# The mixer of a hybrid decoder block, worked in two halves of the tokens instead of in two stages over all of them

## Chip, cores and metric

One Trainium2 chip, eight cores. Each core computes one of the eight sequences of the batch, with the same program and the same weights; no core talks to another. The metric is the device time of the slowest core in microseconds (us); lower is better.

## What is computed

For one sequence of 2048 tokens and width 1024, with 16 learned meta tokens in front, one layer:

```
xn = rms_norm(h, pre_mix_norm)
b_gate, c_gate, h_a, glu_val, glu_gate = split(xn @ w_in)      # each 512 wide
y_a = b_gate * causal_conv3(c_gate * h_a)                      # short convolution group
g   = glu_val * sigmoid(glu_gate)                              # gated linear unit
z   = causal_conv31(g) + bias
y_b = silu(layer_norm(z))                                      # over the 512 channels
h   = h + rms_norm(concat(y_a, y_b) @ w_out)
h   = h + rms_norm(swiglu(rms_norm(h)))                        # w_gate, w_up: 1024 x 2816, w_down back
out = h[16:]
```

Both convolutions are causal and per channel.

## The kernel before

Channels lie on partitions in the mixer, tokens on partitions in the rest. Tokens go in four groups of 512 (`tg`), channels of each group of heads in four chunks of 128 (`cc`); a **unit** is one chunk of one group, so each of the two head groups has 16 units. Every engine has its own hand-written order of instructions, tied to the others by semaphores; nothing is scheduled by a planner.

**Input tiles.** x comes in 16 tiles of 128 tokens (`load_x`, L296, on SP's queue) into eight slots that lie in the memory of `y`. ScalarE squares and sums a tile (`x_sq`, L618) and forms the inverse root with Ln and Exp (`x_rs`, L624 and L627); VectorE scales it (`x_norm`, L809); TensorE transposes it (`x_tr`, L376); VectorE copies it to `xnT` (`x_copy`, L819). The first four tiles are prepared ahead of everything, the next four are begun at GLU unit 1, four more at unit 4 and the last four at unit 8 (`X_AT`).

**GLU stage**, 16 units. For each, TensorE makes value and gate (`glu_v`, `glu_g`, through `proj`, L369, 8 matmuls each), ScalarE the sigmoid (L641), VectorE the product g (L835). SP writes g to DRAM (L316) and reads it back four times shifted (`read_g`, L327, four DMAs) into `g4mem`; three units later (`AHEAD`) TensorE does the long convolution of that unit (`conv`, L433, 32 matmuls), ScalarE adds the bias and squares (L651, L658), VectorE adds up the sums for the layer norm. The read of unit m is issued only behind the write of unit m+1.

**Short convolution stage**, 16 units in the order of the chunks, all four token groups of one chunk after another. TensorE makes c and h (`ch`), ScalarE copies c (L686), VectorE multiplies (L897), ScalarE and VectorE do the three taps (L713, L929, L932), TensorE makes b (bank 4 or 5) and VectorE the product `y` (L949). The weights come through the ring `wring` of six slots on GpSimd's queue (L226), three chunks for each `cc`. The last three long convolutions (13, 14, 15) stand at the start of this stage. The layer norm is spread over it: `ln_sums`, `ln_std`, `ln_var` for the four token groups in units 1 to 4, then 16 pieces (`ln_apply` on VectorE, L918 and L921; `ln_silu` on ScalarE, L705), by

```
def ln_pieces(m):
    return range(max(0, (m - 4) * 16 // 12), max(0, (m - 3) * 16 // 12))
```

so one or two pieces in a unit, two in the last one.

**Output projection.** TensorE multiplies tile by tile (L546, 16 matmuls each) into three pairs of banks; ScalarE squares (L747), VectorE forms the normed result (`post_norm`, L992). TensorE's fourth tile waits for the first one's `post_norm`, which stands on VectorE behind all of the mixer's work. Then come the gate and up projections and the down projection, two halves of the tokens each (L369, L590).

Of the kernel before, what the change touches and what calls it, by code (L numbers as in the profile page):

```python
# [12 lines left out]
S = 2048  # L13
# [12 lines left out]
NWR = 6  # L26
# [9 lines left out]
def build_nc():  # L36
# [48 lines left out]
    y = sb(mixl, "y", [128, 8, S], BF16)  # L85
# [9 lines left out]
    zsr = sb(m1, "zsr", [128, NG, 512], F32, R)  # L95
    zzr = sb(m1, "zzr", [128, NG, 512], F32, R)
# [9 lines left out]
    ystage = y[:, :, :].rearrange("p k t -> p (k t)").bitcast(F32).rearrange("p (s d) -> p s d", s=NXS)  # L106
    junk_x = zb[:, 0, 3 * 512:].bitcast(BF16)
    xn_x = [xn[0][:, :], xn[1][:, :], zb[:, 1, 3 * 512:].bitcast(BF16), zb[:, 2, 3 * 512:].bitcast(BF16)]
# [5 lines left out]
    g4f = g4mem[:, :].bitcast(F32)  # L114
    mean_v = [g4f[:, t * 512:(t + 1) * 512] for t in range(NG)]
    rstd_v = [g4f[:, (4 + t) * 512:(5 + t) * 512] for t in range(NG)]
# [56 lines left out]
    s_var, s_rstd, s_ca, s_cah, s_ya = sem("s_var"), sem("s_rstd"), sem("s_ca"), sem("s_cah"), sem("s_ya")  # L173
    s_tap1, s_tap0 = sem("s_tap1"), sem("s_tap0")
# [7 lines left out]
    for cc in range(4):  # L182
        chunks.append((w_in_d[4 + cc], s_bc, 5 * cc + 5))
        chunks.append((w_in_d[8 + cc], s_bh, 5 * cc + 5))
        chunks.append((w_in_d[cc], s_bb, 4 * cc + 4))
# [3 lines left out]
    C_A, C_F = 0, 12  # L189
# [16 lines left out]

    def adds(m):
        return 3 * (m // 4) + m % 4


    X_AT = {1: 1, 2: 4, 3: 8}

    def ln_pieces(m):

        return range(max(0, (m - 4) * 16 // 12), max(0, (m - 3) * 16 // 12))
# [5 lines left out]
    def pool_prog(pool):  # L221
# [39 lines left out]
        for n in range(C_F + NWR):  # L261
            if n < NWR:

                pool.wait_ge(s_bg, 8 + n + 1)
            load_chunk(n)
            if n in (6, 8, 10, 11):

                hh = (6, 8, 10, 11).index(n)
# [23 lines left out]
    def sp_prog(sp):  # L292
        def load_x(i):
            if i >= NXS:
                sp.wait_ge(s_xn, i - NXS + 2)
            sp.dma_start(out=ystage[:, i % NXS, :], in_=x_d[i * 128:(i + 1) * 128, :]).then_inc(d_x[i % NXS], 16)  # L296
# [69 lines left out]
    def pe_prog(pe):  # L366
# [20 lines left out]
        def x_tr(n):  # L387
            pe.wait_ge(s_xn, n + 1)
            if n >= 2:
# [3 lines left out]
            else:  # L393
                transpose_tile(banks[4 + n % 2], xn_x[(n - 1) % 4], 128, s_xtr)
# [6 lines left out]
        def glu_v(m):  # L401
            if m >= 2:
# [5 lines left out]
        def glu_g(m):  # L408
            if m >= 2:
# [27 lines left out]
        for m in range(NU):  # L437
            cc, tg = m % 4, m // 4
            if cc == 0:
                pe.wait_ge(s_xT, 4 * tg + 5)  # L440
            if tg == 0:
                pe.wait_ge(d_wb[2 * cc], 16)
                glu_meta(cc, 0, s_bvm)
            glu_v(m)
            if tg == 0:
                pe.wait_ge(d_wb[2 * cc + 1], 16)
                glu_meta(cc, 1, s_bgm)
            glu_g(m)
            for t in range(1, NG):
                if m == X_AT[t] + 2:  # L450
                    x_tr(4 * t + 1)
                    x_tr(4 * t + 2)
                if m == X_AT[t] + 3 and t >= 2:
                    x_tr(4 * t + 3)
                    x_tr(4 * t + 4)
            if m >= AHEAD:
                conv(m - AHEAD)
            if m == X_AT[1] + 2:
                x_tr(7)
                x_tr(8)  # L460


        def ch(cc, t):
            n = 5 * cc + t
            col0, ncol = (0, NMETA) if t == 0 else (NMETA + (t - 1) * 512, 512)
            if n >= 2:
                pe.wait_ge(s_cact, n - 1)
            else:
                pe.wait_ge(s_glu, 15 + n)
            proj(banks[n % 2], wring[(C_A + 3 * cc) % NWR], xnT, col0, ncol, s_bc)  # L470
            if n >= 2:
                pe.wait_ge(s_ca, n - 1)
            else:
                pe.wait_ge(s_sig, 15 + n)
            proj(banks[2 + n % 2], wring[(C_A + 3 * cc + 1) % NWR], xnT, col0, ncol, s_bh)


        def ln_sums(tg):
            if tg == 0:
                pe.wait_ge(s_onesr, 1)  # L480
                pe.wait_ge(s_zb, 16)
                pe.wait_ge(s_sq, 16)
# [3 lines left out]
            pe.matmul(banks[6][:, :], ones_f[:, :].bitcast(F32R), zsr[:, tg, :].bitcast(F32R), start=True,  # L486
# [4 lines left out]
            pe.matmul(banks[7][:, :], ones_f[:, :].bitcast(F32R), zzr[:, tg, :].bitcast(F32R), start=True,  # L491
# [3 lines left out]
        def ch_unit(m):  # L495
            cc, tg = m // NG, m % NG
            if tg == 0:
                chunk_landed(pe, C_A + 3 * cc)
                chunk_landed(pe, C_A + 3 * cc + 1)
                ch(cc, 0)  # L500
            if m == 0:
                conv(13)
            ch(cc, tg + 1)

        ch_unit(0)
        conv(14)
        for cc in range(4):
            for tg in range(NG):
# [570 lines left out]
```

## Time and profile before

| what | value |
|---|---|
| time, median of 3 runs | 738.53 us (736.4 to 738.7) |
| profiled execution, its own time | 738.31 us |
| span of its slowest core (core 1) | 736.7 us |
| spans of the eight cores | 731.3 to 736.7 us |
| TensorE busy | 705.7 us, 96% of the span |
| VectorE, ScalarE, GpSimd busy | 286.2, 235.4, 95.9 us |
| granted TensorE clock | 0.996 to 0.999 |
| first projection to first output tile | 20.88 to 214.30 us |

The span is the time from a core's first to its last instruction in the profile; some 1.6 us of the execution's time lie around it. "Busy" of TensorE counts matmuls in flight. A time in brackets behind a row of the timeline is how long the engine stood idle before it, and what released it.

### The profile page before, as it was taken

How to read it: one execution, taken by the hardware profiler on the slowest of the kernel's cores; microseconds unless marked ns; L12 is line 12 of the kernel's file. 1: busy time of each engine (PE TensorE's matmuls, PEld its weight loads, DVE VectorE, ACT ScalarE, POOL GpSimd, SP SyncE). 2: the span in 40 equal slices, each digit the busy share in tenths (PEclk: the TensorE clock that was granted, in tenths of full speed). 3: DMA queues.
4: the chain of work that ended last, by engine and by line, in shares of the span. 5: the costliest groups of instructions: out<-in, count | busy, mean ns of one | idle time of the engine just before them, and what ended most of it. 6: DMA issues, size and time to landing. Idle time of an engine off the chain costs nothing.

```text
span 736.7 us, 11140 instructions; the slowest of 8 cores (731.3 to 736.7 us)
## 1 busy us (share of the span) xinstructions
PE 705.7 (96%) x3860; PEld 324.6 (44%) x3860; DVE 286.2 (39%) x487; ACT 235.4 (32%) x483; POOL 95.9 (13%) x171
## 2 busy tenths in 40 slices
PE   3989988999999999999999999999999999999996
PEld 2444443444444544444444444444444444444442
DVE  4256532479885872121121154432121121113332
ACT  5555533465346652111111142212111111112111
POOL 3400000001002332221221100000111111000000
PEclk9999999999999999999999999999999999999999
DMA  8997787155225999887764552213544544301111
GB/s 205 204 214 178 162 162 165 38 100 100 44 44 103 210 152 191 138 116 118 112 104 74 85 102 79 75 63 87 84 70 75 85 69 75 58 1 58 57 58 57
DMA packets 47128, 76.87 MB, mean 104 GB/s; under 512 B 12881, under 2 KB 23249, under 8 KB 47074
## 3 DMA queue, kind: packets, MB, share of 16 engines
q0 software_dynamic: 21600, 44.57, 38.1%
q1 hardware_dynamic: 25474, 31.59, 15.9%
q8 instruction: 32, 0.52, 0.3%
q14 instruction: 22, 0.18, 0.1%
HBM read 99.70 MB, written 10.53 MB: 150 GB/s over the span
## 4 chain that ended last, share of the span: by engine, by line
PE 86%; DMA 6%; DVE 2%; issue 2%; ACT 2%; SPq 1%; DVEq 0%; ACTq 0%
PE bank L369 57%; PE bank L590 21%; PE bank L546 6%; DMA sb_g4mem<-gd 3%; DMA sb_y<-x 3%; PE bank L433 2%; SPq L327 1%; PE bank L376 1%; DMA gd<-sb_gt 1%; DVE sb_zb L809 1%; DVE sb_gt L835 0%; ACT sb_zb L618 0%; DVE sb_sq L918 0%; ACT sb_tmpA L641 0%; PE bank L417 0%
## 5 line engine op out<-in xcount | busy, mean ns | idle before, releaser
L369 PE MATMUL bank<-sb_xn2T,sb_wr 128*128 128x512 bf16 x1408 | 304.2, 379 | 0.0
L369 PEld LDWEIGHTS bank<-sb_xn2T,sb_wr 128*128 128x128 bf16 x1408 | 137.8, 98 | 166.1
L1021 DVE TENSOR_TENSOR sb_actb<-bank,sb_sring 128x512 bf16<-128x512 f32 x88 | 60.9, 692 | 238.1 <-PE bank L369 236.8
L590 PE MATMUL bank<-sb_w_down,sb_actb 128*128 128x512 bf16 x704 | 152.3, 379 | 0.0
L776 ACT ACTIVATE sb_sring<-bank 128x512 f32<-128x512 f32 x88 | 52.6, 597 | 243.1 <-PE bank L369 243.1
L590 PEld LDWEIGHTS bank<-sb_w_down,sb_actb 128*128 128x128 bf16 x704 | 68.9, 98 | 83.0
L369 PE MATMUL bank<-sb_xnT,sb_wr 128*128 128x512 bf16 (+1 forms) x448 | 85.9, 349 | 0.0
L369 PE MATMUL bank<-sb_xnT,sb_w_out 128*128 128x512 bf16 x256 | 60.3, 387 | 1.1 <-DVE sb_xnT L819 1.1
L369 PEld LDWEIGHTS bank<-sb_xnT,sb_wr 128*128 128x128 bf16 x448 | 38.6, 97 | 46.5 <-issue 3.1
L226 POOL DMA_DIRECT2D sb_wr<-w_gate x44 | 23.2, 528 | 273.5 <-PE bank L369 273.5
L546 PE MATMUL bank<-sb_w_out,sb_y 128*128 128x512 bf16 x256 | 56.9, 379 | 1.4 <-DVE sb_h L992 1.4
L747 ACT ACTIVATE sb_sq_junk<-bank 128x512 bf16<-128x512 f32 x32 | 19.1, 597 | 107.9 <-PE bank L590 107.9
L369 PEld LDWEIGHTS bank<-sb_xnT,sb_w_out 128*128 128x128 bf16 x256 | 23.8, 99 | 32.3 <-issue 7.5
L546 PEld LDWEIGHTS bank<-sb_w_out,sb_y 128*128 128x128 bf16 x256 | 24.7, 98 | 29.9 <-issue 1.8
L433 PE MATMUL bank<-sb_g4mem,sb_w 128*32 128x512 bf16 x512 | 30.6, 380 | 7.6 <-DMA sb_g4mem<-gd 7.6
L964 DVE TENSOR_TENSOR sb_t_tok<-bank,sb_gain_b 128x512 f32<-128x512 f32 x32 | 22.0, 687 | 28.8 <-ACT sb_sq_junk L747 28.8
L226 POOL DMA_DIRECT2D sb_wr<-w_up x44 | 23.2, 528 | 65.6 <-PE bank L369 65.6
L971 DVE TENSOR_TENSOR sb_stats<-sb_stats 128x1 f32<-128x1 f32 x16 | 2.5, 159 | 60.9 <-ACT sb_sq_junk L747 60.9
L226 POOL DMA_DIRECT2D sb_wr<-w_in x12 | 6.4, 534 | 141.2 <-PE bank L369 140.9
L980 DVE SCALAR_TENSOR_TENSOR sb_h<-sb_t_tok,sb_stats,sb_h 128x512 f32<-128x512 f32 x32 | 22.6, 749 | 2.8 <-DVE sb_stats L975 2.8
L992 DVE SCALAR_TENSOR_TENSOR sb_h<-bank,sb_stats,sb_gain_b 128x512 f32<-128x512 f32 x32 | 22.6, 747 | 1.7
L433 PEld LDWEIGHTS bank<-sb_g4mem,sb_w 128*32 128x32 bf16 x512 | 12.9, 96 | 22.6 <-issue 12.4
(93 smaller groups left out, 443.9 us busy)
## 6 DMA issues: line engine op xcount, KB each, us to landing
sb_wr<-w_gate POOLq DMA_DIRECT2D x44, 256.0 KB, 3.5
sb_wr<-w_up POOLq DMA_DIRECT2D x44, 256.0 KB, 4.3
sb_g4mem<-gd SPq DMA_DIRECT2D x64, 135.0 KB, 4.3
sb_y<-x SPq DMA_DIRECT2D x16, 512.0 KB, 7.9
sb_h<-x POOLq DMA_DIRECT2D x16, 512.0 KB, 8.2
out<-sb_h SPq DMA_DIRECT2D x15, 512.0 KB, 2.6
sb_w_down<-w_down POOLq DMA_DIRECT2D x22, 256.0 KB, 7.2
sb_wr<-w_in POOLq DMA_DIRECT2D x12, 256.0 KB, 4.8
```

The source lines that it names most:

```text
L226: pool.dma_start(out=wring[n % NWR][:, :, :].rearrange("p k e -> p (k e)"), in_=chunks[n][0]).then_inc(d_w[n % NWR], 16)
L327: sp.dma_start(out=g4[m % NRG][32 * s4:32 * s4 + 32, :, :], in_=gd[cc, :, u0:u0 + G4W].rearrange("(q c) u -> c q u", q=4)).then_inc(d_g4[m ...
L369: mm = pe.matmul(bank[:, 0:ncol], w[:, k, :], src[:, k, col0:col0 + ncol], start=(k == 0), stop=(k == KD - 1))
L433: mm = pe.matmul(banks[6 + m % 2][32 * q:32 * q + 32, :], w4[:, 4 * cc + q, k, :], g4[m % NRG][:, q, 4 * k:4 * k + 512], start=(k == 0), s ...
L546: mm = pe.matmul(banks[2 * (i % 3) + dh][:, :], y[:, k, i * 128:(i + 1) * 128], w_out[:, k, dh * 512:(dh + 1) * 512], start=(k == 0), stop ...
L590: mm = pe.matmul(banks[bank_d(g) + dh][:, :], actb[:, f, j * 128:(j + 1) * 128], w_down[:, f, dh * 512:(dh + 1) * 512], start=(f == 0), st ...
L747: act.activation(out=dst[:, dh * 512:(dh + 1) * 512], in_=banks[bank0 + dh][:, :], func=AF.Square, accum_out=scol(SH + 2 * i + dh)).then_i ...
L776: act.activation(out=sring[n % 2][:, :], in_=bank_a(n)[:, :], func=AF.Silu).then_inc(s_silu, 1)
L964: dve.tensor_tensor(out=t1_tok[:, cols], in0=banks[bank0 + dh][:, :], in1=gain_b[:, cols], op=ALU.mult).then_inc(s_post, 1)
L980: dve.scalar_tensor_tensor(out=h[:, i, cols], in0=t1_tok[:, cols], scalar=scol(G_RS + i), in1=h[:, i, cols], op0=ALU.mult, op1=ALU.add).th ...
L992: dve.scalar_tensor_tensor(out=dst[:, dh * 512:(dh + 1) * 512], in0=banks[bank0 + dh][:, :], scalar=scol(RS + i), in1=gain_b[:, dh * 512:( ...
L1021: dve.tensor_tensor(out=actb[:, f, t2 * 512:(t2 + 1) * 512], in0=bank_u(n)[:, :], in1=sring[n % 2][:, :], op=ALU.mult).then_inc(s_act, 1)
```

## The change

The mixer is now done in two halves of 1024 tokens: GLU units 0 to 7, short convolution units 0 to 7, GLU units 8 to 15, short convolution units 8 to 15.

- Short units go in pairs (two token groups of one chunk, `ua`), so the weights of that group are loaded twice: 24 chunks in place of 12 through the same ring. The first six are asked for from GLU unit 4 on, the fourth to sixth together behind unit 7's gate. The w_out loads move to chunks 18 to 23.
- x's tiles 8 to 15 are loaded on SP's queue behind the g reads of units 6 and 7 and behind long convolution 5. They use four slots only (`xslot`), so tiles 12 to 15 wait for the `x_norm` of tiles 8 to 11. Those are squared, normalised and transposed in short units 1 to 7 of the first half, and are copied by ScalarE instead of VectorE. Tiles 12 to 15 are squared in GLU units 8 and 9, normalised in 9 and 10, transposed in 10 and 11, copied by VectorE.
- The layer norm of each half's two token groups is formed in units 1 and 4 of its short group. Its pieces are 0 and 1 in the first half's last short unit, 2 to 4 after GLU unit 8, 5 to 7 after GLU unit 11, 8 in short unit 12, 9 and 10 in 13, 11 in 14, and 12 to 15 in 15.
- Long convolutions 5, 6, 7 and 13, 14, 15 stand at the start of the two short groups. The last two columns of c*h of the first half are kept in `ca_meta` for the second.
- `mean` and `rstd` get tiles of their own; `y` is laid out by halves.

(`x_tr(n)`, `x_sq(n)`, `x_norm(n)` and `x_copy(n)` take n from 1: n is tile n-1.)

```
+        done = 3 * cc + 3 if cc < 4 else 12 + 2 * (cc - 3)
+        chunks.append((w_in_d[4 + cc % 4], s_bc, done))
...
+    def ua(a):
+        return a % 8 // 2, 2 * (a // 8) + a % 2
...
+    PIECES_B = {8: (2, 3, 4), 11: (5, 6, 7)}
+    PIECES_A = {7: (0, 1), 12: (8,), 13: (9, 10), 14: (11,), 15: (12, 13, 14, 15)}
...
-                pool.wait_ge(s_bg, 8 + n + 1)
+                pool.wait_ge(s_bg, min(5 + n, 8))
...
         for m in range(NU):
             write_g(m)
-            if m >= 1:
+            if m % 8 >= 1:
                 read_g(m - 1)
-            if m < 8:
-                load_x(8 + m)
-        read_g(NU - 1)
+            if m % 8 == 7:
+                read_g(m)
+            if m == 7:
+                sp.wait_ge(s_bz, 6)
+                for i in range(8, NT):
+                    load_x(i)
...
         def x_tr(n):
             pe.wait_ge(s_xn, n + 1)
...
+        def glu_units(first):
+            for m in range(first, first + 8):
+                cc, tg = m % 4, m // 4
+                if cc == 0:
+                    pe.wait_ge(s_xT, 4 * tg + 5)
...
+                glu_v(m)
...
+                glu_g(m)
...
+                if m in (10, 11):
+                    x_tr(2 * m - 7)
+                    x_tr(2 * m - 6)
+                if m - first >= AHEAD:
+                    conv(m - AHEAD)
...
+        def short_units(first):
+            ch_unit(first)
+            conv(first + 6)
+            for a in range(first, first + 8):
+                if a + 1 < first + 8:
+                    ch_unit(a + 1)
+                cc, tg = ua(a)
+                if a == first:
+                    conv(first + 7)
+                for n in {5: (9,), 6: (10, 11), 7: (12,)}.get(a, ()):
+                    x_tr(n)
+                if a % 2 == 0:
+                    chunk_landed(pe, C_A + 3 * (a // 2) + 2)
+                if a >= 2:
+                    pe.wait_ge(s_ya, a - 1)
+                proj(banks[4 + a % 2], wring[(C_A + 3 * (a // 2) + 2) % NWR], xnT, NMETA + tg * 512, 512, s_bb)
...
+        for hf in range(2):
+            glu_units(8 * hf)
+            short_units(8 * hf)
```

ScalarE, in `glu_units`, and VectorE, in `glu_units` and `short_units`:

```
+                glu(m)
+                if m == 8:
+                    x_sq(13)
+                    x_sq(14)
+                if m == 9:
+                    x_sq(15)
+                    x_sq(16)
+                    x_rs(7, 17, 12, 4, 128)
+                for p in PIECES_B.get({10: 8, 12: 11}.get(m), ()):
+                    ln_silu(p)
+                if m - first >= AHEAD:
+                    conv_out(m - AHEAD)
...
+                glu(m)
...
+                if m == 9:
+                    x_norm(13)
+                    x_norm(14)
+                if m == 10:
+                    x_copy(13)
+                    x_norm(15)
+                    x_copy(14)
+                    x_norm(16)
+                if m == 11:
+                    x_copy(15)
+                    x_copy(16)
+                if m - first >= AHEAD:
+                    ln_add(m - AHEAD)
+                for p in PIECES_B.get(m, ()):
+                    ln_apply(p)
...
+                dve.tensor_tensor(out=ylast(cc, tg), in0=banks[4 + a % 2][:, :],
+                                  in1=tmpB[:, :], op=ALU.mult).then_inc(s_ya, 1)
...
+                for n in {4: (9,), 5: (10, 11), 6: (12,)}.get(a, ()):
+                    x_norm(n)
+                for p in PIECES_A.get(a, ()):
+                    ln_apply(p)
```

## Rows read from the trace of the kernel before

**Rows 1.** Spans and granted clock by core, the slowest one.
```profile
core 1: 736.7 us, clock 0.999
```

**Rows 2.** What TensorE waited for, 47 to 232 us: total, times, longest.
```profile
PE bank L433 <- DMA sb_g4mem<-gd: 6.5, 5, 2.8
PE bank L376 <- DVE sb_xn L809: 1.8, 2, 1.2
```

**Rows 3.** Timeline of TensorE: start, duration, instruction, idle before it.
```profile
66.91 1.91 PE L433 MATMUL bank<-sb_g4mem,sb_w 128*32 128x512 bf16 x32 [0.59 <-DMA sb_g4mem<-gd]
...
85.68 0.61 PE L376 MATMUL bank<-sb_ident_b,sb_xn 128*128 128x128 bf16 x8 [1.21 <-DVE sb_xn L809]
```

**Rows 4.** Timeline of TensorE and SP's queue where the stages meet.
```profile
113.81 3.63 PE L369 MATMUL bank<-sb_xnT,sb_w_out 128*128 128x512 bf16 x16
117.37 1.91 PE L433 MATMUL bank<-sb_g4mem,sb_w 128*32 128x512 bf16 x32
119.21 0.56 PE L369 MATMUL bank<-sb_xnT,sb_wr 128*128 128x16 bf16 x16
119.69 4.45 SPq L327 DMA_DIRECT2D sb_g4mem<-gd  x8
...
127.94 1.91 PE L433 MATMUL bank<-sb_g4mem,sb_w 128*32 128x512 bf16 x32 [2.76 <-DMA sb_g4mem<-gd]
```

**Rows 5.** The chain that ended last: a stretch of short units.
```profile
142.73 5.20 PE bank L369 x24
```

**Rows 6.** Timeline of ScalarE: statistics of the last x tiles, first Silu.
```profile
80.94 1.06 ACT L618 ACTIVATE sb_zb<-sb_y 128x1024 bf16<-128x1024 f32 x1 [3.01 <-DMA sb_y<-x]
...
82.16 1.28 ACT L624 ACT_TABLE_LOAD   x1
...
83.98 1.28 ACT L641 ACT_TABLE_LOAD   x1
85.28 0.60 ACT L641 ACTIVATE sb_tmpA<-bank 128x512 f32<-128x512 f32 x1
...
165.58 1.28 ACT L705 ACT_TABLE_LOAD   x1
```

**Rows 7.** Timeline of VectorE: x_norm of two tiles; two layer-norm pieces.
```profile
84.14 2.48 DVE L809 SCALAR_TENSOR_TENSOR sb_xn<-sb_y,sb_stats,sb_gain_a 128x1024 bf16<-128x1024 f32 x2 [6.43 <-ACT sb_stats L627]
...
172.22 0.68 DVE L918 TENSOR_TENSOR sb_sq<-sb_zb,sb_g4mem 128x512 f32<-128x512 f32 x1
...
173.62 0.69 DVE L918 TENSOR_TENSOR sb_sq<-sb_zb,sb_g4mem 128x512 f32<-128x512 f32 x1
```

**Rows 8.** Timeline of all engines around the first output tiles.
```profile
217.23 0.68 DVE L918 TENSOR_TENSOR sb_sq<-sb_zb,sb_g4mem 128x512 f32<-128x512 f32 x1
...
219.41 0.69 DVE L921 TENSOR_TENSOR sb_sq<-sb_sq,sb_g4mem 128x512 f32<-128x512 f32 x1
220.20 0.82 ACT L705 ACTIVATE sb_y<-sb_sq,sb_parT 128x512 bf16<-128x512 f32 x1 [0.58 <-DVE sb_sq L921]
...
224.63 1.41 DVE L992 SCALAR_TENSOR_TENSOR sb_h<-bank,sb_stats,sb_gain_b 128x512 f32<-128x512 f32 x2
...
226.19 13.97 PE L546 MATMUL bank<-sb_w_out,sb_y 128*128 128x512 bf16 x64 [1.37 <-DVE sb_h L992]
```

**Rows 9.** DMA issues by line: count, KB each, median us to landing.
```profile
sb_g4mem<-gd SPq DMA_DIRECT2D x64, 135.0 KB, 4.3
sb_y<-x SPq DMA_DIRECT2D x16, 512.0 KB, 7.9
...
sb_wr<-w_in POOLq DMA_DIRECT2D x12, 256.0 KB, 4.8
```

**Rows 10.** Windows: length, engines' busy time, granted clock, DMA share, GB/s.
```profile
64.30:119.20 54.90, 49.37 (x470) 22.34 (x467) 24.10 (x35) 22.66 (x37) 3.23 (x6) 1.00 0.81 172
...
163.00:214.30 51.30, 51.30 (x267) 23.69 (x266) 45.09 (x81) 25.98 (x39) 5.28 (x10) 1.00 0.37 60
507.00:647.00 140.00, 140.00 (x651) 63.42 (x649) 28.09 (x41) 24.49 (x41) 20.06 (x38) 1.00 0.48 76
```

More of the change, by code:

```diff
@@ L435, in conv @@
             mm.then_inc(s_bz, 1)
[L437 to L460, printed above, removed]
@@ L467, in ch @@
+        def ch(n, chunk, col0, ncol):
+            if n in (0, 1):
+                pe.wait_ge(s_glu, 7 + n)
+                pe.wait_ge(s_sig, 7 + n)
+            elif n in (12, 13):
+                pe.wait_ge(s_glu, 3 + n)
+                pe.wait_ge(s_sig, 3 + n)
+            else:
                 pe.wait_ge(s_cact, n - 1)
[L468 to L471, printed above, removed]
+            proj(banks[n % 2], wring[chunk % NWR], xnT, col0, ncol, s_bc)
+            if n not in (0, 1, 12, 13):
@@ L472, in ch @@
                 pe.wait_ge(s_ca, n - 1)
-            else:
-                pe.wait_ge(s_sig, 15 + n)
-            proj(banks[2 + n % 2], wring[(C_A + 3 * cc + 1) % NWR], xnT, col0, ncol, s_bh)
+            proj(banks[2 + n % 2], wring[(chunk + 1) % NWR], xnT, col0, ncol, s_bh)
         def ln_sums(tg):
@@ new lines, in ch_unit, with short_units @@
+        def ch_unit(a):
+            if a % 2 == 0 and a < 8:
+                ch(na(a) - 1, NMETA)
+            if a % 8 == 0:
+                conv_out(a + 5)
+            ch(na(a), 512)
+        def short_units(first):
+            ch_unit(first)
+            conv_out(first + 6)
+            for a in range(first, first + 8):
+                tap(a)
+                if a + 1 < first + 8:
+                    ch_unit(a + 1)
+                if a == first:
+                    conv_out(first + 7)
+                if a == 1:
+                    x_sq(9)
+                if a % 8 == 1:
+                    ln_std(2 * (a // 8))
+                if a == 2:
+                    x_sq(10)
+                    x_sq(11)
+                if a == 3:
+                    x_sq(12)
+                    x_rs(6, 13, 8, 4, 128)
+                if a % 8 == 4:
+                    ln_std(2 * (a // 8) + 1)
+                for n in {5: (9,), 6: (10, 11), 7: (12,)}.get(a, ()):
+                    x_copy(n)
+                for p in PIECES_A.get(a - 1, ()) if a > first else ():
+                    ln_silu(p)
+            for p in PIECES_A[first + 7]:
+                ln_silu(p)
@@ L741, in post_stats @@
+        for hf in range(2):
+            glu_units(8 * hf)
+            short_units(8 * hf)
         def post_stats(p, bank0, dst, SH, ST, STD):
@@ L884, in ch, with glu_units @@
-        def ch(cc, t):
-            n = 5 * cc + t
+        def glu_units(first):
+            for m in range(first, first + 8):
+                if m == 2:
+                    x_norm(5)
+                    x_norm(6)
+                if m < 4:
+                    glu_meta(m)
+                glu(m)
+                if m == 2:
+                    x_norm(7)
+                    x_norm(8)
+                if m == 3:
+                    for n in range(5, 9):
+                        x_copy(n)
+                if m == 9:
+                    x_norm(13)
[12 more added lines that the diff above has]
+                    ln_apply(p)
```

366 lines of the change are left out of this document (183 added, 183 removed).

## The prediction

> **What bounds the kernel now.** I read the spans and clocks first: the cores agree and the granted clock is full, so nothing here is a disturbed execution [rows 1]. Then TensorE's waits, split where the x tiles of the first eight are in. From 47 us to the first output tiles it waits for two things only: 6.5 us in five waits for the read-back of g ahead of a long convolution, and 1.8 us in two waits for a normalised x tile, 8.3 us together [rows 2]. Everywhere else it is busy, so the end moves by what TensorE's holds gain or lose. The timeline says what they are: long convolutions held 0.6 to 2.8 us by g, x_tr(13) held by VectorE [rows 3, 4]. Before the latter ScalarE stood 3.0 us for tile 15 of x, then did its squares, a table load, Ln and Exp, another load and only then the sigmoid [rows 6]; the DMA engines were 81% taken in that stretch against 37% in the short stage [rows 10]. That is what the change can win. Last, the meeting of the two stages [rows 4] and the chain into the fourth output tile [rows 8], because the change makes the first happen twice and lengthens the second.
>
> **What is taken away.** x's loads leave GLU units 0 to 7, and units 4 to 7 have no tiles to prepare. At most all of the 8.3 us goes. The holds ahead of 47 us stay: VectorE works without a pause there at tiles 4 to 7, which the change doesn't touch.
>
> The count of matmuls is the same, and so is the count of tap, product and layer-norm instructions. So the rest is new holds, which I place by durations of the rows. Units of work on TensorE: value and gate of a unit 3.56 us, a long convolution 1.84 [rows 4], one projection 5.20/3 = 1.73 [rows 5].
>
> **Meeting of the stages, first time.** Before: gate 15 ended at 117.37, the reads of g 14 and 15 began 2.3 us later, took SP's queue 4.45 us, and long convolution 14 started at 127.94 after a hold of 2.76 [rows 4]. The same stands now at units 6 and 7, with one difference: chunks 3, 4 and 5 of the weights are all asked for when gate 7 ends, some 2 us ahead of the read. A chunk occupies the DMA engines for 0.48 x 140 / 38 = 1.8 us [rows 10], three 5.3. About 3.3 of it is left when the read starts; I take 2.4 as delay, bounds 0 and 5.3. Hold: 2.8 + 2.4 = **5.2 us**. The Trainium skill (DMA: Bandwidth & Descriptors, Queues, rings and completion order) has each DMA engine go round between the queues by packets; by that the read shares evenly with the chunks and the delay is the whole 3.3 us instead of 2.4, and the total below 0.9 more. No row of before shows such a bunch. Long convolution 5 stands where 13 stood, which isn't among the held ones; its read competes with chunk 2 alone. I take nothing, at most 1 us.
>
> **x tiles 8 to 11.** Tile 8 is asked for about 7 us behind gate 7, ScalarE wants it at about 21; landing takes 7.9 [rows 9]. The next tiles have a unit more. Hidden. x_tr(9) to x_tr(11) come 3.5 us behind the products they follow, behind the next unit's two projections, and VectorE needs 3.2 for wake, product and two norms (0.2 + 0.6 + 2.4 [rows 7]): hidden too. x_tr(12) isn't: it stands right behind b-projection 6, but x_norm(12) stands behind product 6, which needs that projection. Wake 0.2, product 0.6, norm 1.28, wake 0.26 (x_tr started at 85.68, its norm ended at 84.14 + 1.28) [rows 3, 7]: **2.3 us**. Bounds 1.9 and 2.6. ScalarE's copy out of a bank is in no row; between VectorE's 0.68 for the same copy and 1.06 + 0.19 for a square of that size. It is covered by a 1.73 us projection and costs nothing; above 1.7 us it would begin to hold glu_v(8).
>
> **GLU units 8 to 11** are where most is lost. Count from 0, the end of b-projection 7. VectorE: product to 0.7, pieces 0 and 1 to 2.1 and 3.5 (173.62 - 172.22 = 1.40 each) [rows 7]. ScalarE: Silu needs a table (1.28), silu(0) and (1) end 4.2 and 4.9; sigmoid needs its own, so sigmoid(8) ends 6.8 though gate 8 was ready at 3.6. No row has Sigmoid behind Silu; each costs 1.28 when its predecessor was Exp [rows 6], and below that is 0, if one table holds both. Two squares (1.24 each with their accumulator read, 80.94 to 82.16 and the gap) to 9.3, sigmoid(9) 9.9, two squares 12.3, then load, Ln, Exp as before: 1.9, to 14.2 [rows 6]. VectorE: glu(8) to 7.6, pieces 2 to 4 to 11.8, glu(9) 12.4, then it waits for Exp: x_norm(13) 14.4 to 15.7, x_norm(14) to 16.9.
> TensorE: values and gates 8, 9 to 7.1; value 10 needs glu(8): hold **0.6**; ready for x_tr(13) at 11.3, gets it at 15.9: hold **4.6**; x_tr(14) **0.7**. It ends at 17.6; value and gate 11 (3.56), x_tr(15) and (16) (1.1) and long convolution 8 (1.84) then end at 24.1. Sigmoid(11) comes behind silu 2 to 4 and must reload: gate ready 21.2, load, sigmoid 23.3, glu(11) 24.0, x_copy(15), (16) 25.3, and value 12 needs those: hold **1.3**. From there pieces 5 to 7 and their silus run beside units 12 and 13, whose order leaves them 4 us or more; nothing held. Reads of g are issued 5 us apart and no x loads run beside them after tile 15, asked for at -2.4: no hold. Sum of this stretch 7.2.
> Here the Trainium skill (ScalarE: Activation LUTs, What ACT_TABLE_LOAD costs) puts a switch at 2.66 us, load and drain together; in the trace the sigmoid starts 1.30 us behind the start of its load [rows 6], so the row disagrees and I go by it. By the page the sum of this stretch would be 5.5 us more, four loads by 1.38.
>
> **Meeting of the stages, second time.** As before, 2.76, but the meta columns' projections (0.56) [rows 4] that stood ahead of long convolution 13 are gone: **3.3 us**. Bounds 2.3 (g lands in its usual 4.3 [rows 9]) and 4.
>
> **Weights twice.** Twelve more chunks. A pair of units takes 10.4 us, two pairs' chunks are in the ring, a chunk lands in 4.8 [rows 9]; each has some 14 us. On GpSimd's queue the w_out loads stand between chunks 18 and 23; the last is asked for four units, 21 us, ahead of its use. Cover for both: the projections themselves. If it failed, TensorE would hold about 5 us at a pair. Cost nothing.
>
> **The tail.** Before, two pieces stood behind the last product, the last ended at 220.1, its silu at 221.0, and the fourth tile waited till 226.19, a hold of 1.37 [rows 8]. Now four pieces stand there. Their cover, three output tiles, is already used up, so both count fully: **2.8 us**. Bounds 1.4 and 3.5. VectorE is less laden in units 8 to 13, but it was behind TensorE by one unit's work at most.
>
> **Sum.** 5.2 + 2.3 + 7.2 + 3.3 + 2.8 = 20.8 us of new or remaining holds, less 8.3: +12.5 us. From the profiled execution's own 738.3 (span 736.7 and 1.6 around it) that is 750.8; the median of the runs is 0.2 higher: **751 us**. Low ends together: contention 0 (-2.4), one table for Silu and Sigmoid (-1.3 at x_tr(13), -1.3 at value 12), give 746; high ends (contention 5.3, tail and second meeting +1.4) give 755.5.
>
> **Rivals.**
> - *Transfers are the only brake (faster).* For it: four fifths of the waits are for DMA [rows 2], and tile 15's lateness began the rest [rows 6]. If x_tr(12) to (16) find their tiles ready and g comes in 4.3 us at both meetings instead of 6.6, holds are 0.5 + 0.5 + 2.8: 738.5 + 3.8 - 8.3 = 734. It decides where x_norm(13) ends by 11; against it stand two silus, two sigmoids, four squares and three table loads queued on ScalarE before it. Chance 0.06.
> - *Engines' holds hidden, meetings as I have them.* 751 - 2.3 - 7.2 = 741.5. It would need VectorE and ScalarE to be a unit ahead of my count. 0.06, half of it within 0.3% of before.
> - *One table, no contention*: 746. 0.13.
> - *The bunch at the first meeting is worse*: chunks, two reads and 4 MB of x on the same engines, each read twice its 6.6 us: 4 us more, 755. For it: 81% share before with less in flight [rows 10]. 0.10.
> - *Every switch drains*: 751 + 5.5 = 756.5. Against it the 1.30 us [rows 6]. 0.05. That is the Trainium skill's figure from the page named above.
> - My forecast: 0.60, own range 747 to 755.
>
> The change does what it says in one respect only partly: tiles 12 to 15 load beside the end of the group, and their preparation falls in the next GLU stage.
>
> **Numbers.** Within 0.3% is what a measurement of this kernel can't tell from no change. Slower 0.90 (all from 741.5 up but a sliver), same 0.04, faster 0.06. Range 742 to 758: it leaves out the faster rival, the hidden one, and the far ends.
>
> **What the profile after would show.** Right: TensorE idle ahead of the transposes of tile 12 by about 4.6 us with ScalarE's second Exp of that half ending 14 us past b-projection 7; 2.3 at tile 11's; long convolutions 6 and 14 as the only ones held by g; the fourth output tile held about 4.2; five or more table loads more on ScalarE; no wait for a weight chunk. Wrong: a sigmoid behind Silu without a load, any wait of TensorE for `wring`, ScalarE waiting for tile 8, 9 or 12, or a VectorE that is behind by a unit when GLU 8 starts. The forecast falls if the holds ahead of the transposes total under 4 us.

## The result and the profile after

The changed kernel takes 762.8 us (median of 4 runs, 760.2 to 765.7), the kernel before 738.5: ratio 1.0337 (1.0312 to 1.0362), **24.2 us slower**. The prediction was 751 us with a range of 742 to 758: the sign was right, half of the loss was missing. Medians and ratios here and below are over the undisturbed runs of both kernels.

The slowest core first, which is now core 2, then what TensorE waited for from 47 us to the first output tiles (total, times, longest), both beside [rows 1, 2]:

```profile
core 2: 760.1 us, clock 0.983
```

```profile
PE bank L468 <- DMA sb_g4mem<-gd: 8.0, 2, 4.4
PE bank L402 <- DVE sb_zb L900: 6.4, 3, 3.9
PE bank L395 <- DVE sb_xnT L910: 1.9, 1, 1.9
PE bank L395 <- DVE sb_gt L926: 1.2, 1, 1.2
PE bank L468 <- ACT sb_zz L710: 1.0, 1, 1.0
```

That is 18.5 us where before had 8.3: +10.2. Their places, in TensorE's timeline (start, duration, instruction, idle before it), with SP's queue at the first meeting of the stages, beside [rows 3, 4]:

```profile
69.23 1.91 PE L468 MATMUL bank<-sb_g4mem,sb_w 128*32 128x512 bf16 x32 [1.05 <-ACT sb_zz L710]
...
79.08 3.21 PE L468 MATMUL bank<-sb_g4mem,sb_w 128*32 128x512 bf16 x32 [4.38 <-DMA sb_g4mem<-gd]
...
126.80 0.61 PE L402 MATMUL bank<-sb_ident_b,sb_zb 128*128 128x128 bf16 x8 [2.24 <-DVE sb_zb L900]
...
137.21 3.61 PE L395 MATMUL bank<-sb_xnT,sb_w_out 128*128 128x512 bf16 x16 [1.17 <-DVE sb_gt L926]
144.75 1.01 PE L402 MATMUL bank<-sb_ident_b,sb_zb 128*128 128x128 bf16 x8 [3.94 <-DVE sb_zb L900]
145.95 1.01 PE L402 MATMUL bank<-sb_ident_b,sb_zb 128*128 128x128 bf16 x8 [0.18 <-DVE sb_zb L900]
146.75 5.24 PE L395 MATMUL bank<-sb_xnT,sb_w_out 128*128 128x512 bf16 x15
...
156.62 3.40 PE L395 MATMUL bank<-sb_xnT,sb_w_out 128*128 128x512 bf16 x15 [1.89 <-DVE sb_xnT L910]
...
186.97 3.06 PE L468 MATMUL bank<-sb_g4mem,sb_w 128*32 128x512 bf16 x32 [3.63 <-DMA sb_g4mem<-gd]
189.96 4.12 PE L395 MATMUL bank<-sb_xnT,sb_wr 128*128 128x512 bf16 x15
...
231.36 10.52 PE L593 MATMUL bank<-sb_w_out,sb_y 128*128 128x512 bf16 x47
```

```profile
68.52 9.00 SPq L350 DMA_DIRECT2D sb_g4mem<-gd  x8
```

In order: long convolutions 5 and 6, x_tr(12), value 10, x_tr(13) and (14), value 12, long convolution 14. These are the places that the prediction names, and no others but long convolution 5. Look at the second column too. A long convolution takes 1.91 us where it isn't held and 3.21 or 3.06 behind a long hold; a transposed tile takes 1.01 instead of 0.61; value and gate 11 take 5.24 instead of 3.61. The same work takes up to 1.7 times as long, and nothing waits within it. The windows say why (stretch, its length, TensorE's busy time, granted clock, DMA share, GB/s):

```profile
74.00:78.00 4.00, 0.70 (x4) 1.00 0.65 151
78.00:82.00 4.00, 2.92 (x32) 0.57 0.88 203
82.00:86.00 4.00, 3.95 (x27) 1.00 0.98 382
...
144.00:148.00 4.00, 3.06 (x19) 0.50 0.58 145
148.00:152.00 4.00, 3.95 (x17) 0.75 0.56 135
...
186.00:190.00 4.00, 3.03 (x33) 0.70 1.10 295
...
247.00:251.00 4.00, 3.60 (x9) 0.50 0.02 4
```

A granted clock of 0.50 is TensorE at 1.2 instead of 2.4 GHz; a value between is a stretch with some of each. In before such windows of the slowest core read 1.00 from 47 us on, also behind its own hold of 2.76 [rows 4]. Here it falls behind each of the four holds of 3.6 us and more and is back within one or two windows of 4 us. The Trainium skill (TensorE: Matmul & The Clock Gate, HAM oscillation) describes just this, a wait for data behind which the matmuls start again at half the clock; these rows agree, 0.50 behind the hold of 3.94 us. The last window has a DMA share of 0.02 and the clock is 0.50 all the same, so traffic beside the products isn't what lowers it.

At the end, the fourth output tile with what stands ahead of it, beside [rows 8]:

```profile
235.04 0.69 DVE L1062 TENSOR_TENSOR sb_y<-bank,sb_tmpB 128x512 bf16<-128x512 f32 x1 [0.17 <-DVE sb_tmpB L1045]
...
240.62 0.69 DVE L1034 TENSOR_TENSOR sb_sq<-sb_sq,sb_rstd 128x512 f32<-128x512 f32 x1
241.41 0.81 ACT L770 ACTIVATE sb_y<-sb_sq,sb_parT 128x512 bf16<-128x512 f32 x1 [0.59 <-DVE sb_sq L1034]
...
247.40 14.93 PE L593 MATMUL bank<-sb_w_out,sb_y 128*128 128x512 bf16 x56 [5.52 <-DVE sb_h L1116]
```

**Where the 24 us are.** The first output tile starts 17.1 us later (231.36 against 214.30) and holds explain 10.2 of it, so 6.9 are left. The stretched instructions nearly fill that: 1.30 (long convolution 6), 0.80 (two transposed tiles), 1.63 (value and gate 11), 1.15 and 0.49 (long convolution 14 and the projections behind it), and 1.16 at 44.87 us (a row shown in the last section), 6.5 in all, and 0.3 more is idle time that the profile puts down to nothing ("issue"). The fourth tile's hold adds 4.15 (5.52 - 1.37). From that tile's start to the next transposed tile it takes 16.3 us instead of 13.8, another 2.5 at half clock. Together 10.2 + 4.15 + 6.9 + 2.5 = 23.7, beside 23.4 between the spans. So **14.3 us are holds**, where the prediction had 12.5, and **9.0 to 9.4 are TensorE's clock** (9.0 by the stretched rows, 9.4 by what the holds leave), where it had none.

That is one core against one core, and they aren't the same core. Over all eight of each profile the split is alike: TensorE's idle time from 47 us to the first output tile grows from 5.0 us to 15.9 in the mean (3.0 to 8.3 by core before, 13.3 to 18.8 after), the fourth tile's hold by 4.15, and what is left, the stretched work, is 8.2.

Two more views. ScalarE's table loads in GLU units 8 to 11, and VectorE's x_norm(13):

```profile
134.24 1.28 ACT L690 ACT_TABLE_LOAD   x1
135.53 0.60 ACT L690 ACTIVATE sb_tmpA<-bank 128x512 f32<-128x512 f32 x1
...
141.24 1.28 ACT L671 ACT_TABLE_LOAD   x1
...
143.06 1.28 ACT L690 ACT_TABLE_LOAD   x1
```

```profile
143.22 2.48 DVE L900 SCALAR_TENSOR_TENSOR sb_zb<-sb_y,sb_stats,sb_gain_a 128x1024 bf16<-128x1024 f32 x2 [1.36 <-ACT sb_stats L674]
```

A sigmoid behind a Silu does load its table, and it starts 1.29 us behind the start of the load. The Trainium skill (ScalarE: Activation LUTs, What ACT_TABLE_LOAD costs) puts a switch at 2.66 us; here too the trace shows half of that. x_norm(13) starts 14.2 us behind the end of b-projection 7 (129.0); the prediction counted 14.4.

### The profile page after: what moved, and what is told of

Its sections match the earlier page's. It is cut to its first block, busy times and chain, and to the rows that moved or that the text cites. A ratio compares the mean times of both kernels' runs of the same rounds, so it can differ in the third digit from the quotient of the medians.

```text
span 760.1 us, 11133 instructions; the slowest of 8 cores (751.5 to 760.1 us)
## 1 busy us (share of the span) xinstructions
PE 710.3 (93%) x3786; PEld 326.8 (43%) x3860; DVE 285.5 (38%) x487; ACT 245.5 (32%) x492; POOL 102.2 (13%) x183
## 4 chain that ended last, share of the span: by engine, by line
PE 86%; DVE 4%; issue 3%; DMA 3%; ACT 3%; SPq 1%; DVEq 0%; ACTq 0%
PE bank L395 55%; PE bank L637 20%; PE bank L593 6%; PE bank L468 3%; DMA sb_g4mem<-gd 2%; PE bank L402 1%; DMA sb_y<-x 1%; DVE sb_zb L900 1%; DVE sb_xnT L910 1%; ACT sb_zb L665 1%; DVE sb_sq L1031 1%; SPq L350 1%; ACT L690 0%; ACT sb_y L770 0%; ACT sb_tmpA L690 0%
## 5 line engine op out<-in xcount | busy, mean ns | idle before, releaser
L593 PE MATMUL bank<-sb_w_out,sb_y 128*128 128x512 bf16 x250 | 58.9, 391 | 5.8 <-DVE sb_h L1116 5.5
L468 PE MATMUL bank<-sb_g4mem,sb_w 128*32 128x512 bf16 x512 | 32.8, 403 | 9.2 <-DMA sb_g4mem<-gd 8.0
L249 POOL DMA_DIRECT2D sb_wr<-w_in x24 | 12.7, 532 | 173.0 <-PE bank L395 173.0
```

Of the source, the lines that this page charges most:

```text
L249: pool.dma_start(out=wring[n % NWR][:, :, :].rearrange("p k e -> p (k e)"), in_=chunks[n][0]).then_inc(d_w[n % NWR], 16)
L468: mm = pe.matmul(banks[6 + m % 2][32 * q:32 * q + 32, :], w4[:, 4 * cc + q, k, :], g4[m % NRG][:, q, 4 * k:4 * k + 512], start=(k == 0), s ...
L593: mm = pe.matmul(banks[2 * (i % 3) + dh][:, :], y[:, i // 8, k, i % 8 * 128:i % 8 * 128 + 128], w_out[:, k, dh * 512:(dh + 1) * 512], star ...
```

## The experiments

Theory 1 is that a long hold of TensorE is followed by a stretch at half clock, which costs some 1 to 3 us each time. The rival is the prediction's own way of counting, in which a hold costs its length, so that the missing 9 us must be waits that it overlooked. A second rival, put on record with e1_fill, is that DMA traffic beside the products slows them. Other rivals concern each hold's cause. The slowest core sets the time and it isn't the same in each kernel, so I read cores one by one. The edits are to the changed kernel unless said otherwise.

**a_ref.** The changed kernel once more, beside the runs of its group.

> The changed kernel as it is, as the measure for the others on this chip: 760 to 765 us, mean granted clock 0.985, holds as in its first profile.

763.0 us. The middle core had a span of 755.5 at clock 0.985. By core the waits for g after 47 us total 3.4 to 9.0 us: these holds differ much between cores.

**e1_fill.** Products that nobody reads, in front of five holds.

```diff
+            if m in (6, 14):
+                pe.wait_ge(s_zb, m - 1)
+                pe.wait_ge(s_sq, m - 1)
+                filler(banks[6], 10 if m == 6 else 8)
...
+            if n == 13:
+                pe.wait_ge(s_ya, 8)
+                filler(banks[5], 10)
...
+            if i == 3:
+                for _ in range(14):
+                    pe.matmul(banks[6][:, :], y[:, 0, 0, 0:128], w_out[:, 0, 0:512], start=True, stop=True)
```

> The changed kernel with matmuls that nobody reads put ahead of five holds of TensorE (5 ahead of x_tr(7), 10 ahead of long convolution 6, 10 ahead of x_tr(13), 8 ahead of long convolution 14, 14 ahead of the fourth output tile), each group shorter than the hold it fills, so that no step starts later or earlier by them. Theory 1 (of the 24 us lost, some 9 are TensorE at its half clock in the stretch behind a long hold): the half-clock stretches behind these holds go, holds keep their ends, 754 us, from 752 to 757. Theory 2 (the slow stretches come from the DMA traffic that lands beside them, not from the pause): no change, 762 to 764.

758.2 us, ratio 1.0275 (1.0217 to 1.0333), mean clock 0.992. The products put in were too few: ahead of the fourth tile 2.5 us of its hold were left, and the group behind it took 13.97 us again in cores 3 and 6 only, some 15.7 in the other six. Ahead of x_tr(13) 1.8 us were left, and the clock fell in every core. Where nothing was put in it could fall too; core 6 at long convolution 5:

```profile
72.87 3.31 PE L484 MATMUL bank<-sb_g4mem,sb_w 128*32 128x512 bf16 x32 [2.70 <-DMA sb_g4mem<-gd]
```

So part of what theory 1 expected. To settle it, every hold had to be filled.

**e7_fill2.** Unread products in front of the holds of half a microsecond and more, as core 2 of after has them.

```diff
+            if m in (5, 6, 13, 14):
+                pe.wait_ge(s_zb, m - 1)
+                pe.wait_ge(s_sq, m - 1)
+                filler(banks[6 + m % 2], {5: 5, 6: 17, 13: 2, 14: 12}[m])
...
+            if n == 12:
+                pe.wait_ge(s_xT, 11)
+                filler(banks[6], 8)
+            if n == 13:
+                pe.wait_ge(s_ya, 8)
+                filler(banks[5], 16)
```

(The same ahead of x_tr(7), of values 4, 10 and 12, and of the fourth output tile.)

> As the first filled kernel, with unread matmuls in front of every hold from the GLU stage on (4 to 22 of them, long convolutions 5, 6, 13, 14, transposes of tiles 6, 11 and 12, values 4, 10 and 12, fourth output tile). Theory 1 (half clock behind holds is all of what the holds don't explain): mean clock 0.995 or more, the unfilled cause is gone, 753 us (738.5 plus 14.3 of longer holds). Theory 2 (only the four longest holds matter): as the first filled kernel, 758 us.

754.9 us, ratio 1.0211 (1.0176 to 1.0246), **8.1 us below a_ref**, with 102 matmuls more. All cores ran at 0.998 or more, and the fourth tile, with 0.8 us of its hold left, reached the next transposed tile in 13.81 us in all eight. Core 2 at the first meeting:

```profile
74.88 3.83 PE L439 MATMUL bank<-sb_w,sb_ident_b 128*128 128x512 bf16 x17
78.64 1.91 PE L487 MATMUL bank<-sb_g4mem,sb_w 128*32 128x512 bf16 x32
```

Long convolution 6 starts when it did in after (78.64 and 79.08), so the g it waits for came no sooner; only the idle time is filled. It then takes 1.91 us instead of 3.21. This shows that idle time of TensorE brings the half clock about, and that the clock is some 8 of the 24 us in the slowest core. The rival has no way to explain a gain from added work. Between the means of the eight cores of the two profiles the gain is smaller, 755.8 to 750.9: the products are counted for core 2, and ahead of long convolution 14, where twelve of them take 2.75 us, the other seven cores of after are held 0 to 1.7 us.

**e2_spread.** The weight chunks are asked for earlier, so none beside the two reads of g.

```diff
-                pool.wait_ge(s_bg, min(5 + n, 8))
+                pool.wait_ge(s_bg, min(3 + n, 7))
```

> The first six weight chunks are asked for two gates earlier each (the last of them at gate 7 of the count instead of three together at gate 8), so none is issued beside the reads of g 6 and 7. Theory 1 (the bunch of chunks delays the read): long convolution 6's hold falls from 4.4 to about 2.8 us, and the half clock behind it goes: 759.5 us. Theory 2 (the two reads alone set that hold, as they did in the kernel before): hold stays over 4 us, 762 to 763.

761.2 us, ratio 1.0305 (1.0243 to 1.0368). SP's queue took 5.38 us for the eight reads instead of 9.00 (4.1 to 6.3 over the cores, 7.3 to 9.3 in after), and the hold ahead of long convolution 6 was gone. Another took its place in every core, 2.4 to 4.0 us ahead of long convolution 5, whose read now met the chunks; the slowest core:

```profile
71.99 3.48 PE L468 MATMUL bank<-sb_g4mem,sb_w 128*32 128x512 bf16 x32 [3.41 <-DMA sb_g4mem<-gd]
```

The bunch is what makes the first meeting longer than before's, but moving it by two units moves the hold.

**e3_tail.** The layer norm's pieces 8 to 15 two by two behind units 12 to 15.

```diff
-    PIECES_A = {7: (0, 1), 12: (8,), 13: (9, 10), 14: (11,), 15: (12, 13, 14, 15)}
+    PIECES_A = {7: (0, 1), 12: (8, 9), 13: (10, 11), 14: (12, 13), 15: (14, 15)}
```

> Layer-norm pieces of the second half two in each of short units 12 to 15, so two and not four stand behind the last product. Theory 1: the fourth output tile is held 2.7 us instead of 5.5, and the half clock behind it goes (2 us): 758 us. Theory 2 (VectorE is then behind by a piece and the tail keeps most of its length): hold 4 us or more, clock still falls, 761 to 762.5.

760.9 us, ratio 1.0304 (1.0217 to 1.0392). The fourth tile was still held 4.55 us (5.52 in after): the pieces taken from behind the last product lay ahead of it and made VectorE late for the product itself, which starts 5.5 us behind the first output tile instead of 3.68.

**e4_order.** ScalarE's squares of x ahead of the sigmoids, the silus spread over units 10 to 12.

```diff
-    PIECES_B = {8: (2, 3, 4), 11: (5, 6, 7)}
+    PIECES_B = {8: (2,), 11: (3, 4, 5)}
+    SILUS_B = {10: (0, 1, 2), 11: (3, 4), 12: (5, 6, 7)}
...
+                if m in (8, 9):
+                    x_sq(2 * m - 3)
+                    x_sq(2 * m - 2)
                 glu(m)
```

> In GLU units 8 to 12 the squares of x tiles 12 to 15 stand ahead of sigmoids 8 and 9, silus 0 and 1 go behind unit 10, and pieces 3 to 7 behind unit 11. Theory 1 (the queue of ScalarE sets the hold ahead of x_tr(13)): hold 3.9 to 1.3 us, that ahead of value 10 gone, value 12 held 1 us, and no half clock there: 755.5 us, 753 to 758. Theory 2 (the tiles come late from memory or VectorE): holds stay over 3 us, above 760.

757.4 us, ratio 1.0257 (1.0170 to 1.0344). x_tr(13) waits 1.41 us instead of 3.94 and value 10 no more:

```profile
143.18 0.61 PE L403 MATMUL bank<-sb_ident_b,sb_zb 128*128 128x128 bf16 x8 [1.41 <-DVE sb_zb L899]
144.38 0.61 PE L403 MATMUL bank<-sb_ident_b,sb_zb 128*128 128x128 bf16 x8 [0.59 <-DVE sb_zb L899]
144.82 5.30 PE L396 MATMUL bank<-sb_xnT,sb_w_out 128*128 128x512 bf16 x15
```

Two Silu tables, two silus and the place of the squares were the cause of that hold, as the prediction counted them. The transposes ran at full clock, but value and gate 11 behind them still took 5.30 us in this core. Four cores did this and four, with the same two holds, took the usual 3.6.

**e5_late.** The meeting's long convolutions (6, 7 and 14, 15) behind the first b-projection.

```diff
-            conv(first + 6)
...
+                if a == first:
+                    conv(first + 6)
+                    conv(first + 7)
```

> Both times the stages meet, long convolutions 6, 7 (14, 15) stand behind the first b-projection instead of ahead of the second and third unit's c and h: 5.3 us more for the reads of g. Theory 1: the holds of 4.4 and 3.6 us go and the half clock behind them with them: 762.8 - 8 - 3.2 = 751.5 us. Theory 2 (the read of g comes later still, or VectorE's sums then hold the layer norm): less than half of it, above 757.

The middle core came down from 755.5 to 750.0 (5.5 us), the kernel only to 761.2, a single execution, where 751.5 was expected: in its slowest core g came later still, for long convolution 7.

```profile
68.12 10.60 SPq L350 DMA_DIRECT2D sb_g4mem<-gd  x8
```

```profile
88.59 1.90 PE L468 MATMUL bank<-sb_g4mem,sb_w 128*32 128x512 bf16 x16 [6.89 <-DMA sb_g4mem<-gd]
```

SP's queue needed 10.6 us for eight reads there and the hold was 6.89; in the other seven cores all waits for g together were 5.5 us at most. The queue's time isn't all of it: core 3 had 10.41 us and waited 3.4 in all. Why g was so late in core 1 stays open.

**e6_all.** e2, e4 and e5 together, the layer norm's later pieces begun at unit 11, x_norm(12) a unit earlier, all five silus of units 10 and 11 in 11.

```diff
-    PIECES_A = {7: (0, 1), 12: (8,), 13: (9, 10), 14: (11,), 15: (12, 13, 14, 15)}
+    PIECES_A = {7: (0, 1), 11: (8, 9), 12: (10,), 13: (11, 12), 14: (13,), 15: (14, 15)}
...
-                for n in {4: (9,), 5: (10, 11), 6: (12,)}.get(a, ()):
+                for n in {4: (9,), 5: (10, 11, 12)}.get(a, ()):
```

> All cures at once: weight chunks asked for earlier, late long convolutions, squares ahead of sigmoids with silus 0 to 4 behind unit 11, tile 11's norm with tile 10's, pieces 8 and 9 in short unit 11 and only 14 and 15 behind the last product. If the holds of the changed kernel are what it lost, the rest is 2 to 3 us at most over the kernel before, or under it: 736 to 742 us, clock 0.995. If the two halves cost something of their own (weights twice, more table loads): 746 or more.

756.7 us, a single execution, 15 us and more above the 736 to 742 expected. By the rule put on record with it, 746 or more means that the halves cost something of their own; but the holds weren't gone, so it doesn't show that. In the six cores of its profile that agree in clock (0.986 to 0.993) TensorE was still idle 9.3 to 13.6 us from 47 us to the first output tile. The tail wasn't cured either: with two pieces behind the last product the fourth tile was held 5.12 us. In core 1 ScalarE, in short unit 12, waits for the variance, then does the logarithm, the exponential, a table load and two silus ahead of its tap (the second row), and the chain is late by that from there to the end:

```profile
210.30 0.63 ACT L760 ACTIVATE sb_mv<-sb_mv 128x512 f32<-128x512 f32 x1 [2.88 <-DVE sb_mv L1023]
...
214.38 0.71 ACT L776 ACTIVATE sb_tmpB<-sb_xn,sb_parT 128x512 f32<-128x512 bf16 x1
```

**e8_best.** e6_all with the unread products of e7_fill2.

> The changed kernel with everything that helped it put together: chunks asked for earlier, the second half's long convolutions 6, 7 and 14, 15 behind the first b-projection, squares ahead of the sigmoids, the layer norm's silus and applications spread over the units, x_norm 12 earlier, and unread products of TensorE in front of the holds that remain. Theory 1: the parts are additive (-5.5 for the late long convolutions, -2 to -3 for the order and the spread, -8 for the clock, less what they share), 745 to 749 us: the halves still lose by about 1% against before, because their holds at the two meetings, about 6 to 8 us, and the end have no counterpart in before. Theory 2 (holds cost their length alone, so unread products give nothing): 755 to 757, as without them.

758.9 us, ratio 1.0284 (1.0254 to 1.0315), where 745 to 749 was expected: **the expectation was wrong**. The clock was 0.995 to 0.999 in all cores, as wanted, but the 102 unread products take 24 us (80 of them 19.3, 22 more 4.9 by their rows), and they are more than the idle time there was to fill. The first output tile starts 8 us later than in those six cores of e6_all (means of 228.5 and 220.3), though 80 products fill part of the idle time ahead of it. Unread products in front of a hold that has gone are a hold themselves. The kernel in which these holds are gone and the clock is full was not reached, so by how much the best form of the halves would lose stays open.

**b2_tail.** The kernel *before*, with only the pieces at its end changed, so that four stand behind the last product.

```diff
     def ln_pieces(m):
+        if m >= 13:
+            return range(12, 16) if m == NU - 1 else range(0)
```

> The kernel before with only the end of the layer norm changed: pieces 12 and 13, which it applies behind units 14 and 13 or 15, wait for the end too, so that four pieces (12 to 15) stand behind the last short product, as in the changed kernel. The halves are not touched. The prediction's term for this: hold of the fourth output tile 1.37 to about 4.2 us, +2.8 us, the rest unchanged. Theory 1: the hold is followed by half clock as in the changed kernel (windows 0.50 and 0.82), so about +2.8 of hold and +2 to +3 of clock, in all +5 to +6 us. Theory 2: hold alone, +2.8 us. If the pieces are not what the end waits for (a third reading, from the run with everything moved, where ScalarE's last unit was the late one), below +1.5 us.

742.7 us, ratio 1.0056 (1.0033 to 1.0080), **+4.1 us** (2.4 to 5.9) for a hold that grew by 2.5. TensorE in core 3, and its granted clock:

```profile
225.91 15.60 PE L548 MATMUL bank<-sb_w_out,sb_y 128*128 128x512 bf16 x64 [3.84 <-DVE sb_h L994]
241.34 0.61 PE L378 MATMUL bank<-sb_ident_b,sb_xn 128*128 128x128 bf16 x8
```

```profile
224.00:228.00 4.00, 2.10 (x6) 0.73 0.00 0
228.00:232.00 4.00, 4.00 (x17) 0.85 1.01 145
```

Hold 3.84 instead of 1.37, then 15.43 us to the next transposed tile instead of 13.81: 2.5 + 1.6 = 4.1. The hold was 3.84 to 3.86 in every core, and in every core the clock fell (0.50 to 0.77 in that first window) and the stretch to the next transposed tile grew, by 1.4 to 2.8 us; before, with 1.37, it fell in none. The interval of the time alone would leave room for the hold alone; the eight cores' rows don't. This is the cleanest of the runs: no halves, no DMA, one hold made longer in the kernel before, and half clock behind it.

**b3_hold.** The kernel before, its last two reads of g asked for later.

```diff
         for m in range(NU):
             write_g(m)
+            if m == NU - 1:
+                sp.wait_ge(s_ca, 1)
```

> The kernel before, with one hold made longer and nothing else: the last two reads of g (for long convolutions 14 and 15) wait for the first short product with c on VectorE (120.91 us in the trace of before), so they leave about 1.4 us later and the hold ahead of long convolution 14 should grow from 2.76 to about 4.2 us, the length that the changed kernel shows at its meetings of stages. Theory 1 (a hold of this length is followed by half clock in TensorE's products, and that, not the hold, is the larger loss): granted clock about 0.6 in the 4 us behind it and 0.75 to 0.9 in the next 4, so 1.4 us of hold and 2 to 3 us of clock, +3.5 to +4.5 us. Theory 2 (a hold costs its own length, as the prediction had it): clock 1.00 behind it as before, +1.4 us.

739.7 us, ratio 1.0023 (1.0004 to 1.0041), +1.7 us where 3.5 to 4.5 was expected. The hold in the slowest core did not grow to 4.2 (it is 2.52), so the test was weaker than meant. Over the cores it grew from 0.6 to 1.7 us on average (longest 2.8 in both kernels). It says two things. In before the hold of 2.76 was that of core 1 alone; the other seven had 0.6 or less. And near that length the clock may fall or not:

```profile
126.77 3.10 PE L435 MATMUL bank<-sb_g4mem,sb_w 128*32 128x512 bf16 x32 [2.52 <-DMA sb_g4mem<-gd]
```

Behind this hold of 2.52 (core 1), and 2.36 in core 6, it fell (3.10 and 2.73 us instead of 1.91); behind 2.76 in core 5 it stayed at 1.00, as in before.

**b1_late.** The kernel before, its long convolutions 14 and 15 behind the first b-projection.

```diff
-        conv(14)
...
+                if m == 0:
+                    conv(14)
+                    conv(15)
```

> The kernel before with its one long hold taken away: long convolutions 14 and 15 stand behind the first b-projection instead of around the first short projections (PE, and ScalarE's and VectorE's reading of them moved alike). At the late spot their reads of g, issued at 119.7 us, have landed. Both theories: the 2.76 us ahead of long convolution 14 go and nothing comes in their place, -2.8 us (735.5 beside 738.3), since the clock behind this hold was 1.00 already. If the first layer norm's sums now come late, it shows as a wait at the first units and the gain is below 1 us.

737.1 us, ratio 0.9989 (0.9972 to 1.0005): no difference that can be told. The hold went, but the time is that of whichever core is slowest, and only core 1 had it. The expected 2.8 us were read from one core.

## Why the prediction was wrong, by its own steps

- **Every hold priced at its own length, the clock taken as full**: this is the step that failed. "The granted clock is full" is true of before's slowest core [rows 1]; I carried it over to a kernel with holds of 4 to 5.5 us, of which before has none from 47 us on. It cost 9.0 to 9.4 us by the rows of core 2, 8.2 in the mean of the cores, and 8.1 by e7_fill2 against a_ref, where the prediction had none. Before's own trace had the sign of it, in cores that I hadn't read: in cores 0 and 5 value and gate take 5.30 us behind holds of 1.55 and 1.05 (last section). No rival had it either, so the range didn't reach. With 8 to 9 for it the sum would have been 759 to 760, and the holds' own error of 1.8 is most of the rest.
- **Meeting, first time: 5.2.** Measured 4.38, in the eight cores 0.9 to 4.7. Place and cause right: SP's queue took 9.00 us for the eight reads instead of 4.45, and e2_spread took the hold away there, at the price of one ahead of long convolution 5. **Long convolution 5: nothing, at most 1.** Measured 1.05 in core 2 behind ScalarE, but 1.3 to 1.7 behind g in five other cores, so "the only ones held by g" holds for the slowest core alone.
- **x_tr(12) 2.3, value 10 0.6, x_tr(13) 4.6, x_tr(14) 0.7, value 12 1.3.** Measured 2.24, 1.17, 3.94, 0.18, 1.89: 9.4 where 9.5 were counted. The walk through ScalarE's queue was right in its order and in x_norm(13)'s time, and e4_order shows it by undoing it.
- **Meeting, second time: 3.3.** Measured 3.63 in core 2, and 0 to 1.7 in the other seven. The term was taken from before's core 1, which stands alone there too (b3_hold), so its agreement is luck: slowest core was set beside slowest core.
- **Tail: +2.8.** Measured +4.15. The four pieces alone are worth +2.5 of hold, as b2_tail shows in all cores. The other 1.65 go with a last product that comes late: 3.68 us behind the start of the first output tile, against 2.00 in b2_tail, with pieces 9, 10 and 11 in front of it. "VectorE is less laden in units 8 to 13" looked at the wrong units; the last three decide.
- **Removed: 8.3.** It is gone from its places, all of it, in the core read. But the other seven cores of before had only 3.0 to 7.1 us to lose, and the 2.76 among the 8.3 was of one core only.
- **Weights twice, nothing; ScalarE's copy, nothing.** Right: TensorE waits for no chunk, and the copy takes 1.02 us. **Silu and Sigmoid in different tables**: right, 1.28 each.
- **The rivals.** *Transfers the only brake* and *holds hidden* are excluded by 18.5 us of waits, *one table, no contention* by the 1.28 us loads and the queue's 9.00 us, *the bunch is worse* by a hold of 4.38 us, less than the 5.2 of the forecast. *Every switch drains* gives 756.5, closer to the result by its number and still wrong: the loads took 1.28 us with the next instruction 0.01 to 0.02 behind them.
- By its own test the forecast stood: the holds ahead of the transposes were to total 4 us or more, and they were 6.4. The step that failed isn't one that this test could see.

## What to carry to other kernels

A hold of the matmul engine that makes it idle for several microseconds has a second price behind it: read the granted clock and the durations of the instructions after the hold, and when a change puts in holds longer than any the old profile has, give the clock a term of its own. Here it was more than half of what the holds themselves added (8.2 against 15 us in the mean of the cores). Read it in all cores, as the slowest one may be one in which it didn't fall. A stage that is run twice has its entry and its exit twice or in half the room; the drain of the second half's side work goes into the last two or three units, so count those and not the average. And a hold that comes from DMA differs between cores: look at it in all of them before it enters a sum.

## What was unexpected of the hardware

**The same hold is followed by half clock in one core and not in another.** At 42 us, ahead of what the change touches, TensorE waits twice for VectorE with two tiles' transposes between. In the kernel before, core 0 and then core 3:

```profile
40.98 1.20 PE L376 MATMUL bank<-sb_ident_b,sb_zb 128*128 128x128 bf16 x16 [1.55 <-DVE sb_xnT L819]
43.23 5.30 PE L369 MATMUL bank<-sb_xnT,sb_w_out 128*128 128x512 bf16 x16 [1.05 <-DVE sb_xnT L819]
```

```profile
41.41 1.20 PE L376 MATMUL bank<-sb_ident_b,sb_zb 128*128 128x128 bf16 x16 [1.56 <-DVE sb_xnT L819]
43.66 3.61 PE L369 MATMUL bank<-sb_xnT,sb_w_out 128*128 128x512 bf16 x16 [1.05 <-DVE sb_xnT L819]
```

The holds are the same within 0.01 us. From 44 to 48 us core 0 was granted 0.63 and core 3 1.00; core 5 went like core 0, core 6 like core 3. This is also the place of the 1.16 us in the sum above, in core 2 of after:

```profile
38.99 1.91 PE L468 MATMUL bank<-sb_g4mem,sb_w 128*32 128x512 bf16 x32
...
42.24 1.20 PE L402 MATMUL bank<-sb_ident_b,sb_zb 128*128 128x128 bf16 x16 [1.34 <-DVE sb_xnT L910]
44.87 4.77 PE L395 MATMUL bank<-sb_xnT,sb_w_out 128*128 128x512 bf16 x15 [1.43 <-DVE sb_xnT L910]
```

```profile
44.00:46.00 2.00, 1.13 (x3) 0.55 0.83 179
```

The hold ahead of x_tr(12) in after is 2.24 or 2.25 us in all eight cores; the clock fell behind it in three and stayed full in five. Single holds in the profiles of all runs give no sharp length either: behind 1.71 us it fell (long convolution 5 took 2.77 us in core 7 of after), behind 3.29 it didn't (e4_order, core 0). Behind x_tr(13)'s 3.93 in after, b2_tail's 3.84 and after's 5.5 at the fourth tile it fell in every core. So a forecast can price the short ones only as a chance.

**A queue can be slow to issue, not only to land.** SP's eight reads of g took its queue 4.45 us in core 1 of before and 9.00 in core 2 of after (10.60 in e5_late), when weight chunks were on the way, and 5.38 in e2_spread, when they weren't; the x loads behind them in the queue start that much later.
